# ScalarE's order within a beat of a product-key expert layer

## The edit

Within a beat ScalarE's list was: gelu of the dots, scaling of one-hots, copy of the group before, gelu of expert tiles. Now the gelu of the dots is the last of the four. It waits for VectorE's second dot product of its pair, which VectorE does in the same beat after the one-hots. No other engine's list changes, and no instruction is added or removed.

```diff
                 if beat == EXPS_AT[1]:
                     exps(1)
-                for n in now(steps_until, beat):
-                    if n % BATCH == BATCH - 1:
-                        gelu_step(n // BATCH)
                 if 0 <= beat - QUADS_AT < QUADS:
                     gates(beat - QUADS_AT)
                 if 0 <= beat - 1 - QUADS_AT < QUADS:
                     copy_quad(beat - 1 - QUADS_AT)
                 for j in now(u_until, beat - GELU_LAG):
                     gelu_u(j)
+                for n in now(steps_until, beat):
+                    if n % BATCH == BATCH - 1:
+                        gelu_step(n // BATCH)
```

## The computation

```python
def peer_ffn(x, wq, keys, u, v):                      # 512 tokens, 1024 wide
    q = (xt @ wq).reshape(t, PEER_HEADS, 2, PEER_KEY_DIM)
    sc = jnp.einsum('thcd,hcnd->thcn', q, keys)
    ...                                               # top 16 of 128, twice; top 16 of the 256 sums
    gate = jax.nn.softmax(top, axis=-1)
    def chunk(args):
        xb, ib, gb = args
        act = jax.nn.gelu(jnp.einsum('td,tkd->tk', xb, u[ib]))
        return jnp.einsum('tk,tkd->td', gb * act, v[ib])
```

## The kernel as it stood

| | before |
|---|---|
| time, median of 3 | 3909.01 us (3907.59 to 3911.07) |
| profiled execution, its own time | 3902.45 us |
| its span | 3900.3 us |
| TensorE busy | 3177.5 us (81%) |
| VectorE busy | 2572.0 us (66%) |
| ScalarE busy | 813.4 us (21%) |
| GpSimd busy | 922.5 us (24%) |
| granted TensorE clock, mean | 0.886 |

### Profiler output for the unedited kernel

How to read it: one execution, slowest core, us unless ns; L and a number is a source line. 1 busy time by engine, 2 the same in 40 slices (tenths; PEclk the granted TensorE clock), 3 DMA queues, 4 the chain that set the end, 5 groups by cost and what they waited for, 6 DMA issues and landing times. The chain is left out here.

```text
span 3900.3 us, 38895 instructions
## 1 busy us (share of the span) xinstructions
PE 3177.5 (81%) x12836; PEld 2259.9 (58%) x12836; DVE 2572.0 (66%) x5206; ACT 813.4 (21%) x1764; POOL 922.5 (24%) x888
## 2 busy tenths in 40 slices
PE   6947877876699999999578478777766999999995
PEld 5725566765466666565266256666755665665652
DVE  3574554899876666666746634548998766666666
ACT  2331323236300000000033313231463000000000
POOL 0011201237422222222200122022373222222221
PEclk9969878986799999999889788788867999999997
DMA  3100112269999999999731001121799999999997
GB/s 102 54 0 1 48 37 78 67 224 287 317 408 417 416 417 417 417 417 405 307 97 38 1 1 48 44 81 65 244 290 330 413 416 417 416 417 417 413 402 289
DMA packets 235338, 943.26 MB, mean 242 GB/s; under 512 B 19584, under 2 KB 85632, under 8 KB 164864
## 3 DMA queue, kind: packets, MB, share of 16 engines
q0 software_dynamic: 73728, 536.90, 34.8%
q1 hardware_dynamic: 95360, 370.31, 24.9%
q10 hardware_dynamic: 66048, 33.56, 2.9%
HBM read 904.52 MB, written 35.65 MB: 241 GB/s over the span
## 5 line engine op out<-in xcount | busy, mean ns | idle before, releaser
L1873 PE MATMUL bank<-peer_x_late,xT 128*128 128x256 f32 x4096 | 953.7, 388 | 128.9 <-DMA xT<-in_peer_ut 82.6
L1873 PEld LDWEIGHTS bank<-peer_x_late,xT 128*128 128x128 f32 x4096 | 790.5, 195 | 350.4 <-DMA xT<-in_peer_ut 124.6
L1980 DVE CUSTOM_DVE_ANT_0 peer_slots<-peer_slots,wide 128x1024 f32<-128x1024 f32 x512 | 626.7, 1224 | 539.0 <-DMA peer_slots<-in_peer_uv,peer_rows 537.7
L1823 POOL DMA_INDIRECT peer_slots<-in_peer_uv,peer_rows x512 | 515.0, 1006 | 1547.3 <-DVE h L1992 1433.7
L1884 PE MATMUL bank<-ring,peer_acts_u 128*128 128x512 f32 x1344 | 614.7, 602 | 59.6 <-issue 38.9
L1992 DVE SCALAR_TENSOR_TENSOR h<-peer_slots,peer_coef,h 128x1024 f32<-128x1024 f32 x512 | 657.0, 1283 | 9.3
L1884 PEld LDWEIGHTS bank<-ring,peer_acts_u 128*128 128x128 f32 x1344 | 255.1, 192 | 339.7 <-issue 304.9
L1914 ACT ACTIVATE peer_coef<-peer_dots 128x2 f32<-128x2 f32 x256 | 51.7, 202 | 1373.0 <-DVE peer_dots L1980 1373.0
L1884 PE MATMUL bank<-ring,wide 128*128 128x512 f32 x704 | 324.0, 605 | 12.3 <-DVE wide L2000 12.0
L1862 PE MATMUL bank<-peer_hot 128*128 128x128 f32 x1024 | 224.1, 389 | 96.6 <-POOL peer_hot L1832 56.3
L1862 PEld LDWEIGHTS bank<-peer_hot 128*128 128x128 f32 x1024 | 197.1, 286 | 124.1 <-ACT peer_hot L1927 82.5
(11 more groups left out here) (455 smaller groups left out, 4036.3 us busy)
## 6 DMA issues: line engine op xcount, KB each, us to landing
xT<-in_peer_ut SPq DMA_DIRECT2D x256, 512.0 KB, 21.4
ring<-in_peer_uv SPq DMA_DIRECT2D x256, 512.0 KB, 21.4
gates<-peer_staging ACTq DMA_DIRECT2D x32, 1024.0 KB, 7.1
peer_staging<-gates SPq DMA_DIRECT2D x32, 1024.0 KB, 24.4
ring<-in_w_in SPq DMA_DIRECT2D x48, 512.0 KB, 3.6
ring<-in_peer_wq SPq DMA_DIRECT2D x32, 512.0 KB, 3.6
nsa_w<-in_cmp_w SPq DMA_DIRECT2D x2, 4096.0 KB, 12.1
ring<-in_w_out SPq DMA_DIRECT2D x16, 512.0 KB, 4.5
```

The source lines that it names most:

```text
L1823: nc.gpsimd.indirect_dma_start(out=p.slots[:, n % ROW_SLOTS, :], out_offset=None, in_=A["peer_uv"], in_offset=bass.IndirectOffsetOnAxis(ap ...
L1873: last = nc.tensor.matmul(k.bank[bank_of[j]][:, 0:DENSE], u_raw[:, j % U_RING, b * P:(b + 1) * P], p.x_late[:, b, :], start=b == 0, stop=b ...
L1980: nc.vector.tensor_tensor_reduce(out=u, in0=u, in1=k.wide[:, t, :], scale=1.0, scalar=0.0, op0=ALU.mult, op1=ALU.add, accum_out=p.dots[:, ...
```

## Expected

The prediction took VectorE to set the pace where gate groups are built, waiting for TensorE's group matmuls. Removing 32 waits of 0.47 us gives 15 us, taken as 16, so 3909 becomes 3893 us, range 3883 to 3906.

## On the chip

Run time stayed within half a per cent, down by 0.16%.

The changed kernel took 3901.03 us, the one before 3909.42 us, medians of 16 runs each. The ratio is 0.9984 with a 95% interval of 0.9976 to 0.9991: 6.3 us less on 3909 (3.5 to 9.4). The profiled execution after has a span of 3896.5 us.

What follows compares the result with a forecast made beforehand.

Steps and rivals of the forecast that it cites:

- What bounds the stage, and which wait goes: Where gate groups are built, VectorE sets the pace; its 28.0 us wait for TensorE's group matmuls falls once in four beats.
- The size of that gain: In the group beats, 32 waits times 0.47 us of TensorE idle time give 15 us, taken as 16 us.
- The late gelu is consumed three steps later, so its delay is hidden: The dots' gelu, moved last in its beat, was claimed to cost nothing because its result is used three steps later.
- The opposite side: Dense beats: dots' gelu behind expert tiles' gelu; a tenth of 294.4 us reaching row sums gives 3922 us; slower 0.04.
- The gain reaches the end, and transfers do not eat it: The dense stream, a fixed amount of transfers, starts earlier, so the gain should reach the end; some may become row waits.
- transfers bound the dense stretch: The dense stream after the group building was taken as bound by transfers, a fixed amount that starts earlier.

## Afterwards

### Why the prediction was right in sign and wrong in size

**The main cause.** The reorder does two things. In the beats that build gate groups it takes out a wait of VectorE and gains 12.2 us in the two traces (149.5 to 143.4 us a layer in the mean, from the 17th one-hot instruction to the last, called the stage here); with the new order in these beats alone the kernel took 3900.13 against 3910.85 us, ratio 0.9968 (0.9955 to 0.9980), 12.5 us. In the dense beats behind them it puts the gelu of the sparse dots behind the gelu of a dense expert tile and loses time; with the new order there alone it took 3917.99 us, ratio 1.0015 (1.0004 to 1.0026), 5.9 us more. Together that is -6.6 us, and the change measured -6.3 us (-9.4 to -3.5) where 16 us less were forecast. A second timing of the same kernel gave -11.7 us (-16.0 to -7.0), so that the two halves add up this closely in the first is partly luck.

**What bounds the stage, and which wait goes: right.** The forecast read that VectorE's one-hots waited once per four groups for TensorE, because ScalarE stood before a gelu that waited for VectorE's dot product. That wait fell from 28.0 to 8.7 us, TensorE runs two groups without a gap, and the usual cycle of four groups fell from 10.92 to 10.29 us. ScalarE's scaling moved from behind the dot product to 0.6 us before its end as soon as its place in the list changed. The Trainium skill, in "PSUM — Partial Sum Buffer", section "Engine vs sequencer instructions", says that ScalarE's queue is strictly first in, first out; the trace agrees, since these 0.6 us came with the place in the list alone.

**The size of that gain: too large.** It was put at 32 waits of 0.47 us, 15 us, and taken as 16. The stage gained 12.2 us. Two terms were missing. Four of the 32 waits, 5.8 us of the 28.0, lie in the first beats in which groups are built, while the next chunk's experts are being chosen, and stayed. In the other 28, 22.3 us of wait became 3.0, but VectorE's own work grew: a dot product and GpSimd's scaling now meet otherwise, and half the dots of the stage take 1.39 instead of 1.22 us. In the usual cycle 0.86 us of wait gave 0.63 us. With GpSimd's scaling left out all dots took 1.21 to 1.22 us and the cycle 10.12 us. The Trainium skill, in "GPSIMD Engine Reference", section "1. Specifications", says that GpSimd shares its SBUF interfaces with VectorE and contends with instructions that have two inputs there; the dot has two. The runs agree in part: some dots beside a scaling took 0.17 us longer, others did not.

**"The late gelu is consumed three steps later, so its delay is hidden": this step failed.** The forecast put the delay of the dots' gelu at nothing. That holds in the group beats and not in the dense ones. There ScalarE takes a tile's gelu first, and that waits for TensorE, 13.2 us where one tile's weights came late. The dots' gelu behind it came 15.5 us after its dots were done (1748.58 to 1764.10 us), VectorE stood still for the coefficient that it needs for its next row sum, and the next gather of expert rows went out late. Such waits were 10.7, 13.2 and 12.3 us in the three traces with the new order in the dense beats and all else as it was, and 4.2 and 3.0 us in the two with the old one. The dense stretch, from the last one-hot to the layer's last row sum, went with them: 925.5 us a layer in the mean of the first three traces, 921.7 in the two others. That is 4 us a layer, about as long as the extra waits (12.1 - 3.6 = 8.5 us for both).

**That it is this wait.** Most of the waits stand at the same few row sums in each trace, so their effect can be read there. From a layer's 201st row sum to its 213th took 48.2 to 48.9 us in the ten layers, of the eight traces, that had at most 1.6 us of coefficient waits in this stretch, and 51.8 to 54.0 us in the six that had 3.5 to 6.2 us of them. So the wait holds up the row sums by most of its own length. How much of that is left at the layer's end differs: in the kernel before, layer 2 had 4.2 us of such waits and layer 1 none, and both dense stretches took 920.9 us; with the new order but GpSimd's scaling left out there were 6.1 us of them, nearly all in layer 1, and the stretches took only 921.2 and 919.8 us. With the new order in the dense beats alone, but the tile's gelu taken up a beat later, the waits fell to 0.9 us, the stretches to 922.9 and 920.7 us, and the time was that of before (ratio 1.0001, 0.9992 to 1.0011). The changed kernel with the same later gelu was not clearly faster than without (0.9978, 0.9966 to 0.9989), and a later tile gelu with the old order everywhere was not run, so a gain of its own is not excluded.

**How much the whole change loses: known within a few microseconds only.** The second timing of the changed kernel did not stand apart from the order kept to the group beats (3900.83 and 3900.13 us). The times hold scatter that the change has no part in: in the eight traces the stretch ahead of the first one-hot took 833.9 to 840.0 us, and that from the last row sum of layer 1 to the first one-hot of layer 2 took 829.7 to 836.3 us. Without these stretches, from a layer's first one-hot to its last row sum, the two layers took 2207.5 us before and 2197.7 us with the order kept to the group beats, and 2204.3 and 2205.1 us in the two traces of the changed kernel. There the dense beats took back about 7 of 9.8 us; these are single executions.

**The opposite side was named with the right mechanism and the wrong price.** The forecast gave this wait as the strongest way to a slower kernel, at 29 us, a tenth of the time that ScalarE waits for TensorE's tiles. It was 5.9 us (1.6 to 10.2), and the forecast left it out of the likeliest sum, where it belonged.

**The gain reaches the end, and transfers do not eat it: right in the main.** With the group beats alone changed, the stage gained 12.7 us in the trace and the time 12.5 us (7.8 to 17.6), though that trace lost 2.9 us again in the dense stretches. VectorE's waits for rows went from 537.7 us in all to 543.1 us with the change and 544.6 us with the group beats alone. That transfers bound the dense stretch, as the forecast had it, was not tested: from 1250 to 1350 us of the trace before, the transfers' share is 1.02 and TensorE is busy 97.38 of 100.00 us.

### What to carry to other kernels

Moving an instruction to the end of a loop body changes every stage that runs the same body: for each stage ask what now stands ahead of it and how long that can wait, not only how soon its result is needed. A slack of some steps covers the mean wait, but not the one tile in many whose load is late; look at the longest wait in the list, 12.9 us here, beside the slack. Where single times scatter by more than a change is worth, compare the stretches that it touches: with the new order and GpSimd's scaling in it the stage took 143.2 to 143.6 us in seven layers of eight, while the times of the changed kernel ranged over 12 us. And when an engine's wait goes, look for what its work then meets: count what a cycle lost, not what the wait measured.

### What the runs showed of the hardware that was not expected

A VectorE dot over two 128x1024 inputs took 1.39 us instead of 1.22 us in about half of its executions in the stage, mostly the second of the cycle's two dots, and nowhere once GpSimd's 128x128 scaling was left out. GpSimd pays more: its scaling takes between 0.63 us and 3.1 us, and its busy time rose from 176.0 to 185.3 us with the same instructions. Other dots that ran beside a scaling kept 1.21 us (the one at 933.26 us above), so it is not every overlap that costs; which part of one does was not settled.
